# RWKV chunks on one Trainium2 core: the filling quarters gathered behind the first squarings, each inverse product behind the next squarings

## The chip, the core and the metric

One program on one core of a Trainium2 chip. The metric is device time in microseconds from the first to the last instruction of the program, as the median of repeated executions. Engines are named as in the profile: PE (TensorE, matmuls), PEld (its weight loads), DVE (VectorE), ACT (ScalarE), POOL (GpSimd), SP (SyncE, which issues the DMAs).

## The reference, cut to what matters

Two networks run one after the other on 256 tokens of width 1024, in fp32, two layers each: `first_block` (two SwiGLU blocks, pooling, convolution and neighbourhood attention), then `second_block`, whose layers have a mixer with three branches (MLA, GLA, RWKV), a memory attention and two SwiGLU blocks. The change touches the RWKV branch of the second network only. Per head (8 heads of 64) it is a recurrence over the tokens:

```python
def step(state, inp):
    r_t, w_t, k_t, v_t, kk_t, a_t = inp
    sa = jnp.einsum('bhij,bhj->bhi', state, kk_t)
    state = (state * w_t[:, :, None, :]
             - sa[..., None] * (kk_t * a_t)[:, :, None, :]
             + v_t[..., None] * k_t[:, :, None, :])
    return state, jnp.einsum('bhij,bhj->bhi', state, r_t)
```

The kernel computes it in chunks of 64 tokens. Inside a chunk the recurrence is a triangular system, (I - A) u = x with A strictly lower triangular, 64 by 64 per head. Its inverse is the product (I + A)(I + A^2)(I + A^4)..., so the kernel squares A five times and multiplies a running inverse by each power.

## The kernel before

**Products of large weights.** The big products of the kernel are done in three fp32r matmuls each (`three`, lines 391 to 393): the weight tile is split into a high part (`w_hi`, ACT, line 717, `act_split`) and a low part (`w_lo`, DVE or POOL, line 940, `low_part`). A piece is 128 by 1024 weights, and there are six raw buffers and three split buffers (`RAW, SPLIT = 6, 3`): the piece that is three ahead can be split only when the present one has been used up (`piece_used`).

**Fillings.** The mixer's big input projection is cut into such pieces, and PE works through them as filling between the small steps of the branches. `Filling` (called `fill`) does it on PE by quarters of a piece: one quarter is 6 matmuls (128x128 weights, 256 columns), so `fill(1)` is 24 matmuls and `fill(0.25)` is 6. `Taking` (called `take`) is its counterpart on ACT: for every piece that ends within the quarters passed, it splits the piece three ahead, and after every second piece it copies the result out of PSUM (line 834). All engines run the same numbers of quarters, in program order.

**The chunk loop.** There are 4 chunks in a layer and 2 layers, so 8 chunks. In a chunk PE (`pe_rwkv`) does, in this order: turns (line 1657), Gram products (1665, 1667), `fill(1)`, the right hand side (1684, 1685), then five rounds i = 1..5. A round is: squarings i (lines 1693 and 1695: 8 heads, both orientations; in round 5 only 1693), `fill(0.25)`, inverse product i (line 1703, reads power i and the running inverse i-1). After the rounds come the solution (line 1710), state and output products (1716 to 1725). The engines are tied by semaphores:

- ACT copies one orientation of power i out of PSUM (line 1755, `rw_pow_a`), and then takes the quarter.
- DVE copies the other (line 1817, `rw_pow_b`), then adds inverse product i to the running inverse (line 1821, `rw_inv`). After the first add it also prepares the next chunk's inputs (`chunk_in`, lines 1794 to 1797: four operations), which is done in three of the four chunks.
- Squarings i wait for both copies of power i-1. Inverse product i waits for ACT's copy of power i and for the add i-1. Line 1710 waits for the fifth add.

All matmuls of a round besides the filling have 64 by 64 weights of one half of the rows. In the trace each appears as two records, which is not two matmuls of the program: eight heads are the 16 records of line 1703.

Of the kernel before, what the change touches and what calls it, by code (L numbers as in the profile page):

```python
# [20 lines left out]
ALU = mybir.AluOpType  # L21
# [38 lines left out]
CHUNKS = S // CHUNK  # L60
# [84 lines left out]
def build(nc, a, out, stop=None):  # L145
    ctx = ExitStack()
    with ctx:
# [5 lines left out]
        def sem(name):  # L153

            if name not in sems:
                sems[name] = ctx.enter_context(nc.semaphore(name))
            return sems[name]
# [11 lines left out]
        ps = ctx.enter_context(nc.psum_tensor("ps", [P, 8, 512], F32))  # L169
# [125 lines left out]
        rw_t = yT[:, 4:6, :].rearrange("p a (k t) -> p a k t", k=4)  # L295
# [1333 lines left out]
        POWERS = 5  # L1629
        W = CHUNK  # L1630
# [3 lines left out]
        HEADS = [(t, slice(64 * half, 64 * half + 64)) for t in range(4) for half in range(2)]  # L1634
# [8 lines left out]
        def four(bank):  # L1643

            return ps[:, bank, 0:4 * W].rearrange("p (t c) -> p t c", t=4)

        def pe_rwkv(pe, fill):
            pe.wait_ge(sem("rw_scaled"), 1)
            for n in range(CHUNKS):
# [13 lines left out]
                for t, o in HEADS:  # L1663
                    for bank, keys in ((4, rw_bh), (6, rw_kh)):
# [3 lines left out]
                                          stop=True)  # L1668
# [4 lines left out]
                def power(i, t, o):  # L1673

                    return (rw_pow[o, 2 * (i % 2), t, :],
                            rw_pow[o, 2 * (i % 2) + 1, t, :] if i else rw_g[o, 0, t, 0:W])
# [5 lines left out]
                for t, o in HEADS:  # L1682
                    x = ps[o, 7, t * W:(t + 1) * W]
                    nc.tensor.matmul(x, rw_c[o, 0, t, :], rw_st[o, t, :], start=True, stop=False)
                    mm = nc.tensor.matmul(x, rw_g[o, 1, t, 0:W], rw_tok[o, 0, t, :], start=False, stop=True)
                mm.then_inc(sem("rw_x"), 1)
                for i in range(1, POWERS + 1):
                    if i > 1:
                        pe.wait_ge(sem("rw_pow_a"), POWERS * n + i - 1)
                        pe.wait_ge(sem("rw_pow_b"), (POWERS - 1) * n + i - 1)  # L1690
                    for t, o in HEADS:
                        a, b = power(i - 1, t, o)
                        mm = nc.tensor.matmul(ps[o, 0, t * W:(t + 1) * W], b, a, start=True, stop=True)  # L1693
                        if i < POWERS:
                            mm = nc.tensor.matmul(ps[o, 1, t * W:(t + 1) * W], a, b, start=True, stop=True)
                    mm.then_inc(sem("rw_pow"), 1)
                    fill(0.25)

                    pe.wait_ge(sem("rw_pow_a"), POWERS * n + i)
                    if i > 1:  # L1700
                        pe.wait_ge(sem("rw_inv"), POWERS * n + i - 1)
                    for t, o in HEADS:
                        mm = nc.tensor.matmul(ps[o, 5, t * W:(t + 1) * W], power(i, t, o)[0], rw_t[o, (i - 1) % 2, t, :],  # L1703
                                              start=True, stop=True)
                    mm.then_inc(sem("rw_inv_mm"), 1)

                pe.wait_ge(sem("rw_x_taken"), n + 1)
                pe.wait_ge(sem("rw_inv"), POWERS * (n + 1))
# [35 lines left out]
        def act_rwkv(act, take):  # L1744
            for n in range(CHUNKS):
                act.wait_ge(sem("rw_turned"), n + 1)
                nc.scalar.activation(rw_tok[:, 0:2], ps[:, 0, :].rearrange("p (b t c) -> p b t c", b=2, t=4), ACT.Copy)\
                    .then_inc(sem("rw_tok"), 1)
                nc.scalar.activation(rw_tok[:, 2], four(1), ACT.Copy).then_inc(sem("rw_tok"), 1)
                take(1)  # L1750
                act.wait_ge(sem("rw_x"), n + 1)
                nc.scalar.activation(rw_x, four(7), ACT.Copy).then_inc(sem("rw_x_taken"), 1)
                for i in range(1, POWERS + 1):
                    act.wait_ge(sem("rw_pow"), POWERS * n + i)
                    nc.scalar.activation(rw_pow[:, 2 * (i % 2)], four(0), ACT.Copy).then_inc(sem("rw_pow_a"), 1)
                    take(0.25)
                act.wait_ge(sem("rw_y"), n + 1)
                nc.scalar.activation(rw_kk[:, :, n * W:(n + 1) * W], four(4), ACT.Copy).then_inc(sem("rw_y_taken"), 1)
            act.wait_ge(sem("gn_centred"), 1)
# [25 lines left out]
        def dve_rwkv(dve, steps, lows):  # L1785
# [16 lines left out]
            for n in range(CHUNKS):  # L1802
# [4 lines left out]
                for b in range(2):  # L1807
# [3 lines left out]
                nc.vector.tensor_tensor(rw_t[:, 0], rw_g[:, 0, :, 0:W], blocks("eye2", W), ALU.add)  # L1811
                nc.vector.tensor_tensor(rw_pow[:, 0], four(7), blocks("lower", W), ALU.mult)\
                    .then_inc(sem("rw_grams_taken"), 1)
                for i in range(1, POWERS + 1):
                    if i < POWERS:
                        dve.wait_ge(sem("rw_pow"), POWERS * n + i)
                        nc.vector.tensor_copy(rw_pow[:, 2 * (i % 2) + 1], four(1)).then_inc(sem("rw_pow_b"), 1)
                    dve.wait_ge(sem("rw_inv_mm"), POWERS * n + i)
                    if i > 1:
                        dve.wait_ge(sem("rw_inv"), POWERS * n + i - 1)  # L1820
                    nc.vector.tensor_tensor(rw_t[:, i % 2], four(5), rw_t[:, (i - 1) % 2], ALU.add)\
                        .then_inc(sem("rw_inv"), 1)
                    if i == 1 and n + 1 < CHUNKS:
                        chunk_in(n + 1)
                dve.wait_ge(sem("rw_u"), n + 1)
                nc.vector.tensor_copy(rw_u, four(0)).then_inc(sem("rw_u_taken"), 1)

# [790 lines left out]
```

## Time and profile before

| | |
|---|---|
| median of 3 runs | 2770.7 us (2768.76 to 2781.58) |
| the profiled execution, its own time | 2770.02 us |
| its span in the trace | 2768.2 us |
| PE busy | 2695.6 us, 97% of the span |
| DVE / ACT / POOL busy | 67% / 51% / 8% |
| mean granted TensorE clock | 0.991 |

The page gives the busy share of each engine, the chain of work that ended last, and the costliest lines. A granted clock of 1.00 is 2.4 GHz and 0.50 is 1.2 GHz. In a timeline a row stands for one instruction or several alike (xN), with its start and how long it lasts from the first's start to the last's end. The durations of matmuls overlap: a 64x64 record lasts 0.22 us, but the next one starts 0.03 us later. So the time that work takes on PE is read from start to start. In what follows the second of the eight chunks (1410 to 1434 us) is followed.

### The profile page before, as it was taken

To read this page: it belongs to the slowest core of one execution; us is meant where nothing else is said; L and a number is where in the kernel's file an instruction comes from. 1 tells how busy PE (TensorE), PEld (TensorE's weight loads), DVE (VectorE), ACT (ScalarE), POOL (GpSimd) and SP (SyncE) were. 2 spreads that over 40 slices of the span, in tenths; PEclk is the share of its full clock that TensorE was granted. 3 is DMA by queue.
4 is the path that set the end of the run, shared out by engine and by line. 5 is a ranking of instruction groups with operands and counts; after the bars stand their busy time and mean duration, and the time that the engine had idled before them with its cause. 6 is when DMAs were issued, how large, how long until landed. Compare 5 with 4: busy or idle time off the path is not lost.

```text
span 2768.2 us, 47826 instructions
## 1 busy us (share of the span) xinstructions
PE 2695.6 (97%) x18836; PEld 2357.5 (85%) x18836; DVE 1843.0 (67%) x2888; ACT 1401.6 (51%) x2191; POOL 217.4 (8%) x95
## 2 busy tenths in 40 slices
PE   8999999999999999999999999999999999999998
PEld 7888688888978878889899898888888889989887
DVE  5667666766767677776742756777775763375777
ACT  4455544544555454456633456445446642455544
POOL 0000000000000000005225000000002422400000
PEclk9999999999999999999999999999999999999999
DMA  8765366577535656663323554665664421464564
GB/s 239 215 190 167 92 190 186 173 224 198 164 120 167 187 154 190 187 194 115 105 74 108 162 183 121 196 189 177 188 206 133 127 85 56 160 185 135 176 189 129
DMA packets 622971, 445.38 MB, mean 161 GB/s; under 512 B 28048, under 2 KB 589488, under 8 KB 622320
## 3 DMA queue, kind: packets, MB, share of 16 engines
q1 hardware_dynamic: 622832, 443.43, 53.9%
q8 instruction: 99, 1.62, 0.2%
q14 instruction: 40, 0.33, 0.0%
HBM read 442.32 MB, written 1.05 MB: 160 GB/s over the span
## 4 chain that ended last, share of the span: by engine, by line
PE 88%; DVE 8%; ACT 2%; issue 1%; DMA 0%; SPq 0%; DVEq 0%; ACTq 0%
PE ps L517 22%; PE ps L519 11%; PE ps L391 8%; PE ps L393 7%; PE ps L392 7%; PE ps L407 7%; PE ps L408 7%; PE ps L409 7%; DVE w_lo L940 2%; PE ps L702 1%; PE ps L678 1%; PE ps L1703 1%; PE ps L1693 1%; ACT sq L1195 1%; PE ps L1665 1%
## 5 line engine op out<-in xcount | busy, mean ns | idle before, releaser
L940 DVE TENSOR_TENSOR w_lo<-raw,w_hi 128x1024 fp32r<-128x1024 f32 x705 | 861.9, 1224 | 437.9 <-ACT w_hi L717 437.0
L717 ACT ACTIVATE w_hi<-raw 128x1024 fp32r<-128x1024 f32 x800 | 844.8, 1056 | 494.4 <-PE ps L393 251.3
L517 PE MATMUL ps<-in_both,w_hi 128*128 128x512 f32 x2688 | 956.3, 398 | 1.7 <-DVE w_lo L940 1.6
L519 PE MATMUL ps<-in_both,w_lo 128*128 128x256 f32 x2688 | 754.2, 281 | 0.0
L517 PEld LDWEIGHTS ps<-in_both,w_hi 128*128 128x128 f32 x2688 | 505.1, 188 | 126.2 <-DVE w_lo L940 3.4
L391 PE MATMUL ps<-in_both,w_hi 128*128 128x256 f32 x1664 | 488.2, 293 | 31.7 <-DVE in_both L1017 10.7
L519 PEld LDWEIGHTS ps<-in_both,w_lo 128*128 128x128 f32 x2688 | 507.5, 189 | 6.2
L393 PE MATMUL ps<-in_both,w_lo 128*128 128x256 f32 x1664 | 474.0, 285 | 0.0
L392 PE MATMUL ps<-in_both,w_hi 128*128 128x256 f32 x1664 | 473.9, 285 | 0.0
L759 ACT ACTIVATE work<-ps 128x256 f32<-128x256 f32 x336 | 129.5, 385 | 537.9 <-PE ps L519 537.9
L940 POOL TENSOR_TENSOR w_lo<-raw,w_hi 128x1024 fp32r<-128x1024 f32 x90 | 216.9, 2412 | 2167.9 <-ACT w_hi L717 2167.9
L391 PEld LDWEIGHTS ps<-in_both,w_hi 128*128 128x128 f32 x1664 | 322.0, 194 | 46.9 <-issue 11.5
L392 PEld LDWEIGHTS ps<-in_both,w_hi 128*128 128x128 f32 x1664 | 322.1, 194 | 1.0 <-issue 0.5
L393 PEld LDWEIGHTS ps<-in_both,w_lo 128*128 128x128 f32 x1664 | 321.8, 193 | 0.0
L407 PE MATMUL ps<-w_hi,hid_hi 128*128 128x512 f32 x704 | 277.0, 393 | 2.3 <-DVE ps L1146 2.3
L408 PE MATMUL ps<-w_lo,hid_hi 128*128 128x512 f32 x704 | 275.9, 392 | 0.0
L409 PE MATMUL ps<-w_hi,hid_lo 128*128 128x512 f32 x704 | 274.1, 389 | 0.0
L1036 DVE TENSOR_TENSOR work<-ps,work 128x256 f32<-128x256 f32 x336 | 142.0, 423 | 105.8 <-ACT work L759 103.3
L407 PEld LDWEIGHTS ps<-w_hi,hid_hi 128*128 128x128 f32 x704 | 132.1, 188 | 36.7 <-DVE ps L1146 3.6
L409 PEld LDWEIGHTS ps<-w_hi,hid_lo 128*128 128x128 f32 x704 | 132.2, 188 | 29.2
L408 PEld LDWEIGHTS ps<-w_lo,hid_hi 128*128 128x128 f32 x704 | 132.2, 188 | 21.1
L988 DVE TENSOR_TENSOR in_both<-arena,in_both 128x512 fp32r<-128x512 f32 x44 | 31.8, 745 | 93.8 <-ACT in_both L723 93.6
(347 smaller groups left out, 3071.8 us busy)
## 6 DMA issues: line engine op xcount, KB each, us to landing
raw<-in_w_ffn_in SPq DMA_DIRECT2D x176, 512.0 KB, 3.7
raw<-in_w_mix SPq DMA_DIRECT2D x112, 512.0 KB, 3.7
raw<-in_ffn_w_gate SPq DMA_DIRECT2D x88, 512.0 KB, 3.9
raw<-in_ffn_w_up SPq DMA_DIRECT2D x88, 512.0 KB, 3.8
raw<-in_ffn_w_down SPq DMA_DIRECT2D x88, 512.0 KB, 4.0
raw<-in_w_ffn_out SPq DMA_DIRECT2D x88, 512.0 KB, 4.1
raw<-in_w_in SPq DMA_DIRECT2D x40, 512.0 KB, 3.7
raw<-in_w_out SPq DMA_DIRECT2D x32, 512.0 KB, 3.6
```

The lines of the kernel that those rows point to most:

```text
L391: nc.tensor.matmul(o, lh, rh, start=first, stop=False, **kw)
L392: nc.tensor.matmul(o, lh, rl, start=False, stop=False, **kw)
L393: return nc.tensor.matmul(o, ll, rh, start=False, stop=last, **kw)
L407: nc.tensor.matmul(o, left_hi[:, tok], right_hi, start=first, stop=False, **kw)
L408: nc.tensor.matmul(o, left_hi[:, tok], right_lo, start=False, stop=False, **kw)
L409: return nc.tensor.matmul(o, left_lo[:, tok], right_hi, start=False, stop=last, **kw)
L517: nc.tensor.matmul(bank.rearrange("p (a t) -> p a t", a=2), hi[:, k, :], in_both[:, k, :, :], start=(k == 0), stop=False, skip_group_check ...
L519: mm = nc.tensor.matmul(bank[:, 0:S], lo[:, k, :], in_hi[:, k, :], start=False, stop=(k == KD - 1), skip_group_check=True)
L717: nc.scalar.activation(w_hi[:, e % SPLIT, :], raw[:, e % RAW, :], ACT.Copy).then_inc(sem("split_high"), 1)
L759: nc.scalar.activation(part[:, j % 2, i, :], gate_up_bank(j, i)[:, S:2 * S], ACT.Copy)\
L940: eng.tensor_tensor(w_lo[:, e % SPLIT, :], raw[:, e % RAW, :], w_hi[:, e % SPLIT, :].bitcast(F32), ALU.subtract)\
L1036: nc.vector.tensor_tensor(o, gate_up_bank(j, i)[:, 0:S], part[:, j % 2, i, :], ALU.add).then_inc(sem("summed"), 1)
```

## The change

On PE the five `fill(0.25)` become one `fill(1.25)` behind squarings 1 (30 matmuls in one run), and inverse product i moves behind squarings i+1. The fifth follows the fourth. ACT takes the five quarters in one go behind its first copy. DVE adds product i-1 behind its copy of power i, and `chunk_in` follows the first add, which is now in round 2. The number and the kind of the instructions stay the same on all engines.

```diff
+                def inverse(i):
+                    pe.wait_ge(sem("rw_pow_a"), POWERS * n + i)
+                    if i > 1:
+                        pe.wait_ge(sem("rw_inv"), POWERS * n + i - 1)
+                    for t, o in HEADS:
+                        mm = nc.tensor.matmul(ps[o, 5, t * W:(t + 1) * W], power(i, t, o)[0], rw_t[o, (i - 1) % 2, t, :],
+                                              start=True, stop=True)
+                    mm.then_inc(sem("rw_inv_mm"), 1)
...
                     mm.then_inc(sem("rw_pow"), 1)
-                    fill(0.25)
-                    pe.wait_ge(sem("rw_pow_a"), POWERS * n + i)
...
-                    mm.then_inc(sem("rw_inv_mm"), 1)
+                    if i == 1:
+                        fill(1.25)
+                    else:
+                        inverse(i - 1)
+                inverse(POWERS)
...
                     nc.scalar.activation(rw_pow[:, 2 * (i % 2)], four(0), ACT.Copy).then_inc(sem("rw_pow_a"), 1)
-                    take(0.25)
+                    if i == 1:
+                        take(1.25)
...
                     if i > 1:
-                        dve.wait_ge(sem("rw_inv"), POWERS * n + i - 1)
-                    nc.vector.tensor_tensor(rw_t[:, i % 2], four(5), rw_t[:, (i - 1) % 2], ALU.add)\
-                        .then_inc(sem("rw_inv"), 1)
-                    if i == 1 and n + 1 < CHUNKS:
+                        added(i - 1)
+                    if i == 2 and n + 1 < CHUNKS:
                         chunk_in(n + 1)
+                added(POWERS)
```

Line numbers shift in the changed kernel: its squarings are lines 1703 and 1705, its inverse product line 1693, its solution line 1716, ACT's copy of a power line 1761, DVE's copy line 1832, DVE's add line 1826, `chunk_in` lines 1801 to 1804.

PE in the second chunk, from the end of squarings 2 to the start of squarings 3, before (L1695 squaring, L391 to L393 a filling quarter, L1703 inverse product, L1693 squaring):

```order
L1695 MATMUL ps<-yT 64x64
L391 MATMUL ps<-in_both,w_hi 128x256
L392 MATMUL ps<-in_both,w_hi 128x256
L393 MATMUL ps<-in_both,w_lo 128x256
L391 MATMUL ps<-in_both,w_hi 128x256
L392 MATMUL ps<-in_both,w_hi 128x256
L393 MATMUL ps<-in_both,w_lo 128x256
L1703 MATMUL ps<-yT 64x64 [waits rw_inv,rw_pow_a]
L1703 MATMUL ps<-yT 64x64 x7
L1693 MATMUL ps<-yT 64x64 [waits rw_pow_b,rw_pow_a]
```

The same place after the change (L1705 squaring, L1693 inverse product 1, L1703 squaring):

```order
L1705 MATMUL ps<-yT 64x64
L1693 MATMUL ps<-yT 64x64 [waits rw_pow_a]
L1693 MATMUL ps<-yT 64x64 x7
L1703 MATMUL ps<-yT 64x64 [waits rw_pow_b,rw_pow_a]
L1705 MATMUL ps<-yT 64x64
```

Between squarings 2 and squarings 3 only the eight matmuls of an inverse product are left, and it is the product of the round before.

DVE in the second chunk, rounds 1 and 2, before (L1817 copy of a power, L1821 add, L1794 to L1797 `chunk_in`):

```order
L1817 COPY yT<-ps 128x256 [waits rw_pow]
L1821 TENSOR_TENSOR yT<-ps,yT 128x256 [waits rw_inv_mm]
L1794 TENSOR_TENSOR work<-arena,work 128x256
L1795 TENSOR_TENSOR work<-arena,work 128x256
L1796 TENSOR_TENSOR work<-arena,work 128x256
L1797 TENSOR_TENSOR work<-arena,work 128x256
L1817 COPY yT<-ps 128x256 [waits rw_pow]
L1821 TENSOR_TENSOR yT<-ps,yT 128x256 [waits rw_inv,rw_inv_mm]
```

After (L1832 copy, L1826 add, L1801 to L1804 `chunk_in`):

```order
L1832 COPY yT<-ps 128x256 [waits rw_pow] x2
L1826 TENSOR_TENSOR yT<-ps,yT 128x256 [waits rw_inv_mm]
L1801 TENSOR_TENSOR work<-arena,work 128x256
L1802 TENSOR_TENSOR work<-arena,work 128x256
L1803 TENSOR_TENSOR work<-arena,work 128x256
L1804 TENSOR_TENSOR work<-arena,work 128x256
L1832 COPY yT<-ps 128x256 [waits rw_pow]
L1826 TENSOR_TENSOR yT<-ps,yT 128x256 [waits rw_inv,rw_inv_mm]
```

`chunk_in` stood ahead of DVE's copy of power 2 and now stands ahead of its copy of power 3.

ACT in the fourth chunk of a layer, before (L1755 copy of a power, L717 split of a weight piece, L834 copy of a filled slot, L1758 copy of the output):

```order
L1755 ACTIVATE yT<-ps 128x256 [waits rw_pow]
L717 ACTIVATE w_hi<-raw 128x1024 [waits piece_used,weights_here5]
L1755 ACTIVATE yT<-ps 128x256 [waits rw_pow] x4
L717 ACTIVATE w_hi<-raw 128x1024 [waits piece_used,weights_here0]
L834 ACTIVATE arena<-ps 128x512 [waits piece_used]
L1758 ACTIVATE work<-ps 128x4x64 [waits rw_y]
```

After:

```order
L1761 ACTIVATE yT<-ps 128x256 [waits rw_pow]
L717 ACTIVATE w_hi<-raw 128x1024 [waits piece_used,weights_here5]
L717 ACTIVATE w_hi<-raw 128x1024 [waits piece_used,weights_here0]
L834 ACTIVATE arena<-ps 128x512 [waits piece_used]
L1761 ACTIVATE yT<-ps 128x256 [waits rw_pow] x4
L1765 ACTIVATE work<-ps 128x4x64 [waits rw_y]
```

The second split and the slot's copy stood behind the copies of all powers, and now stand ahead of the copies of powers 2 to 5. In the other three chunks of a layer one split alone stands between the first copy and the rest.

## Rows read from the trace of the kernel before

**Rows 1.** Page: the busy engines, and the chain that ended last by engine

```profile
PE 2695.6 (97%) x18836; PEld 2357.5 (85%) x18836; DVE 1843.0 (67%) x2888; ACT 1401.6 (51%) x2191; POOL 217.4 (8%) x95
PE 88%; DVE 8%; ACT 2%; issue 1%; DMA 0%; SPq 0%; DVEq 0%; ACTq 0%
```

**Rows 2.** Busy time of a stretch: start:end, length, PE, PEld, DVE, ACT, POOL, clock, DMA

```profile
1386.00:1482.00 96.00, 93.05 (x2014) 87.52 (x2013) 34.69 (x77) 27.75 (x53) 25.84 (x11) 1.00 0.22 63
```

**Rows 3.** Waits: engine line <- waited for: us in total, times, longest

```profile
PE ps L1710 <- DVE yT L1821: 5.0, 8, 0.6
```

**Rows 4.** Timeline of PE, second chunk: start, us, engine, line, operation

```profile
1418.15 0.33 PE L1693 MATMUL ps<-yT,work 64*64 64x64 f32 x4
...
1418.96 0.33 PE L1695 MATMUL ps<-work,yT 64*64 64x64 f32 x4
1419.23 0.39 PE L391 MATMUL ps<-in_both,w_hi 128*128 128x256 f32 x1
1419.45 0.28 PE L392 MATMUL ps<-in_both,w_hi 128*128 128x256 f32 x1
...
1419.92 0.28 PE L393 MATMUL ps<-in_both,w_lo 128*128 128x256 f32 x1
1420.13 0.68 PE L1703 MATMUL ps<-yT 64*64 64x64 f32 x16
1420.65 0.33 PE L1693 MATMUL ps<-yT 64*64 64x64 f32 x4
...
1429.62 0.68 PE L1703 MATMUL ps<-yT 64*64 64x64 f32 x16
1430.92 0.68 PE L1710 MATMUL ps<-yT 64*64 64x64 f32 x16 [0.62 <-DVE yT L1821]
```

**Rows 5.** Timeline of DVE, second chunk

```profile
1419.33 0.42 DVE L1817 COPY yT<-ps 128x256 f32<-128x256 f32 x1 [2.98 <-PE ps L1695]
1420.86 0.43 DVE L1821 TENSOR_TENSOR yT<-ps,yT 128x256 f32<-128x256 f32 x1 [1.10 <-PE ps L1703]
...
1422.54 0.42 DVE L1817 COPY yT<-ps 128x256 f32<-128x256 f32 x1
...
1430.35 0.42 DVE L1821 TENSOR_TENSOR yT<-ps,yT 128x256 f32<-128x256 f32 x1 [1.56 <-PE ps L1703]
```

**Rows 6.** Timeline of ACT, from the second chunk to the fourth

```profile
1419.33 0.39 ACT L1755 ACTIVATE yT<-ps 128x256 f32<-128x256 f32 x1 [0.55 <-PE ps L1695]
...
1434.11 0.38 ACT L1758 ACTIVATE work<-ps 128x256 f32<-128x256 f32 x1 [4.89 <-PE ps L1725]
...
1457.73 0.38 ACT L1758 ACTIVATE work<-ps 128x256 f32<-128x256 f32 x1 [4.89 <-PE ps L1725]
1459.13 0.60 ACT L1747 ACTIVATE work<-ps 128x512 f32<-128x512 f32 x1 [1.02 <-PE ps L1657]
1459.62 0.38 ACT L1749 ACTIVATE work<-ps 128x256 f32<-128x256 f32 x1
...
1477.02 1.06 ACT L717 ACTIVATE w_hi<-raw 128x1024 fp32r<-128x1024 f32 x1 [0.57 <-PE ps L393]
1477.99 0.58 ACT L834 ACTIVATE arena<-ps 128x512 f32<-128x512 f32 x1
```

**Rows 7.** Timeline of PE, end of the last filling quarter, fourth chunk

```profile
1476.65 0.28 PE L393 MATMUL ps<-in_both,w_lo 128*128 128x256 f32 x1
```

**Rows 8.** Timeline of PE, a pause in the GLA branch, then two matmuls elsewhere

```profile
1351.90 1.99 PE L1483 MATMUL ps<-arena 64*128 64x256 f32 x8 [1.61 <-DVE yT L1588]
...
1542.12 0.41 PE L393 MATMUL ps<-in_both,w_lo 128*128 128x256 f32 x1
1542.33 0.41 PE L391 MATMUL ps<-in_both,w_hi 128*128 128x256 f32 x1
```

**Rows 9.** Busy time by stretches, columns as in Rows 2

```profile
1354.00:1357.00 3.00, 3.00 (x8) 0.82 (x6) 1.54 (x6) 2.78 (x5) 0.00 (x0) 0.50 0.91 250
1426.00:1431.00 5.00, 4.38 (x90) 3.87 (x87) 1.56 (x4) 1.13 (x3) 2.37 (x1) 1.00 0.22 63
```

More of the change, by code:

```diff
@@ L1696, in pe_rwkv @@
                     mm.then_inc(sem("rw_pow"), 1)
-                    fill(0.25)
-                    pe.wait_ge(sem("rw_pow_a"), POWERS * n + i)
[L1700 to L1704, printed above, removed]
-                    mm.then_inc(sem("rw_inv_mm"), 1)
+                    if i == 1:
[3 more added lines that the diff above has]
+                inverse(POWERS)
                 pe.wait_ge(sem("rw_x_taken"), n + 1)
@@ L1813, in dve_rwkv, with added @@
                     .then_inc(sem("rw_grams_taken"), 1)
[L1814 to L1817, printed above, removed]
+                def added(i):
                     dve.wait_ge(sem("rw_inv_mm"), POWERS * n + i)
@@ L1822, in dve_rwkv @@
                         .then_inc(sem("rw_inv"), 1)
-                    if i == 1 and n + 1 < CHUNKS:
+                for i in range(1, POWERS + 1):
+                    if i < POWERS:
+                        dve.wait_ge(sem("rw_pow"), POWERS * n + i)
+                        nc.vector.tensor_copy(rw_pow[:, 2 * (i % 2) + 1], four(1)).then_inc(sem("rw_pow_b"), 1)
+                    if i > 1:
+                        added(i - 1)
+                    if i == 2 and n + 1 < CHUNKS:
                         chunk_in(n + 1)
+                added(POWERS)
                 dve.wait_ge(sem("rw_u"), n + 1)
```

## The prediction, made before the run

> **What bounds the kernel now.** I read the page's busy shares and its chain first: PE is busy for 97% of the span, and 88% of the chain that ended last is PE's [rows 1]. Then the stretch with the first layer's four chunks: PE is busy for 93.05 us of 96, at a granted clock of 1.00 [rows 2]. Then the waits: PE waits within the rounds at one place only, ahead of the solution (L1710), 8 times and 5.0 us in all [rows 3]. So a chunk costs what PE must issue, and whatever makes PE wait is added in full. Last, the timelines of the three engines side by side, for the links between them.
>
> From start to start, a round before is [rows 4]: squarings to filling 1418.15 to 1419.23, 1.08 us; the quarter up to the inverse product, 1420.13, 0.90; the inverse product up to the next squarings, 1420.65, 0.52. Together 2.50. While PE does the quarter, ACT and DVE copy the power (1419.33 to 1419.72 and 1419.75) [rows 5, 6], so that the quarter covers the copies and the inverse product covers nothing. From squarings 1 to the solution it is 1430.92 - 1418.15 = **12.77 us**. All 8 chunks do the same work there.
>
> **What is saved on PE.** Going into a quarter and out of it costs time of its own. Squarings are eight groups of 4 records, the first at 1418.15, the eighth at 1418.96, so 0.116 apart, and they end at 1419.08, yet the first filling matmul starts at 1419.23 (0.15); the second follows it by 0.22 where the next four take 0.47, 0.12 each (0.10); after the last, at 1419.92, the next product starts 0.21 later and not 0.12 (0.09) [rows 4]. That is 0.34 for each interruption. Five interruptions become one, so the rounds have up to 4 x 0.34 = 1.36 us less of such time, while four of the five inverse products now come straight behind squarings and pay a small step there (16 records take 0.46, the next squarings start at 0.52: 0.06 each; the fifth comes behind the fourth). In the end, what PE alone would need after the change:
>
> - squarings 1 to squarings 2: 1.08 + 0.90 + 24 more filling matmuls x 0.12 = 4.86
> - squarings 2, 3, 4, each with an inverse product: 8 x 0.116 + 0.06 + 0.52 = 1.51, three times 4.53
> - squarings 5 (half as many, 0.46 + 0.06) and inverse product 4 (0.52): 1.04
> - inverse product 5 to the solution, as now: 1430.92 - 1429.62 = 1.30
>
> That is 11.73, or 1.04 less than 12.77. Eight times is 8.3 us: this is the most that the change can give.
>
> **What is uncovered.** The quarters hid the copies, and now they are gone from between squarings 2, 3, 4 and 5. Squarings i+1 need both copies of power i. From the start of squarings to the start of the copies it is 1.18 (1418.15 to 1419.33), the slower copy, DVE's, takes 0.42 [rows 4, 5], and PE starts again 0.15 after a DVE operation that it waited for has ended (1430.35 + 0.42 = 1430.77, L1710 at 1430.92) [rows 4, 5]. So squarings cannot follow squarings in less than 1.18 + 0.42 + 0.15 = **1.75 us**. PE has work for 1.51 of these. The restart of 0.15 is the one row that shows PE held by DVE in this loop. With no cost at all below and twice as much above, the link is 1.60 to 1.90; I take 1.75.
>
> Behind squarings 5 it is tighter. Inverse product 4 starts at 0.52. Its add starts 0.73 after it (1429.62 to 1430.35), takes 0.42, and inverse product 5 needs it: 0.52 + 0.73 + 0.42 + 0.15 = 1.82, where PE has work for 1.04. So the sum for a chunk is 4.86 + 3 x 1.75 + 1.82 + 1.30 = **13.23 us, 0.46 more than before**. The removed handovers are real, but they were worth less than the cover they came with.
>
> **What else is queued.** On DVE, `chunk_in` moves from ahead of copy 2, where the trace shows it pushing that copy to 1422.54 (ACT's comes as early as its data allows), to ahead of copy 3. Before, the quarter hid it. Now: inverse product 1 starts 0.99 after squarings 2, its add 0.73 later at 1.72, and from that add to the next copy it is 1422.54 - 1420.86 = 1.68 [rows 5], so copy 3 starts at 3.40, ends at 3.82, and squarings 4 start at 3.97 where they could at 3.50. That is 0.47 more in each of the chunks with `chunk_in`, 6 of the 8. From there on the add of product 2 and the rest fall into line again.
>
> On ACT, `take(1.25)` stands between copy 1 and copy 2. In the first three chunks of a layer a piece ends after 4, 3 or 2 of the five quarters, its split of 1.06 us is over before squarings 2 are, and ACT comes in time. In the fourth chunk two pieces end, one of them with the last quarter, and it also ends a slot. The last filling matmul starts at 1.08 + 0.69 + 2.88 = 4.65 after squarings 1; ACT's split starts 0.37 later (1476.65 to 1477.02) [rows 6, 7], the copy of the slot 0.97 after that, and what is next on ACT 0.49 later (1459.13 to 1459.62) [rows 6]: 6.48. Copy 2 is wanted at 4.86 + 1.18 = 6.04. With ACT's copy of 0.39 and the 0.15, squarings 3 start at 7.02 and not 6.61: 0.41 more, in 2 of the 8 chunks.
>
> POOL's low parts and SP's loads hang on `piece_used` only. The pieces end earlier than before or at the same time, the number in a chunk stays 2.25 pieces, and PE had no wait for them in this stretch, so I put them at nothing. Their cover is the tail of the chunk without fillings. The state products and the tail of the chunk are unchanged, and `chunk_in` is still over long before the next chunk's turns.
>
> **The sum.** 8 x 0.46 + 6 x 0.47 + 2 x 0.41 = 3.7 + 2.8 + 0.8 = 7.3 us slower. Against the profiled execution's own time that is 2770.0 + 7.3 = 2777.3; the median of the three runs lies 0.7 above that execution, which makes **2778**. This is 0.26% over 2770.7. A measurement of this kernel can tell some 0.5%, 13.9 us, from no change, so the forecast is "the same", on the slower side.
>
> **Rival 1: the links are hidden, and PE's own work decides.** If PE waits for nothing new, the time is 2770.7 - 8.3 = 2762. For it: matmuls are issued back to back, and the copies are short. Against it: the 1.18 contains squarings themselves, and 1.18 + 0.42 alone is 1.60, more than 1.51. It would need the restart to cost nothing, and the add behind squarings 5 to vanish. Even so it stays within the 0.5%.
>
> **Rival 2: the clock falls in the thinned rounds.** The rounds now hold only 64x64 matmuls with pauses: behind squarings 5, PE issues for 0.98 and 0.46 in 3.12 us, and pauses for the remaining 1.68. The trace has a stretch on either side of this. With one pause of 0.62 the clock stays at 1.00 (1426 to 1431); after a pause of 1.61 and 2 us of matmuls on half of the rows (from 1351.90) it is at 0.50, 1.2 GHz, for about 3 us, while PE is busy [rows 8, 9]. There a filling matmul takes 0.21 from start to start and not 0.12 (1542.12 to 1542.33). 3 us at that pace do what takes 1.7 at the other, so 1.3 us is lost, and some 1.5 if the slow stretch reaches a little beyond that row. One fall in each chunk adds 12 us to the sum: 2790, slower by 0.7%. From five of the eight chunks on it leaves the 0.5%. Two falls in each would make 2802. For it: the pauses are longer and closer together than anywhere in the rounds before. Against it: the pauses come in pieces of 0.24, 0.8 and 0.8, not in one.
>
> The Trainium skill (TensorE: Matmul & The Clock Gate, "A second HAM failure mode: psum-queue depth-cycling") tells of a kernel in which PE paused briefly and often between groups of matmuls that went round the PSUM banks, and whose clock went to and fro, so that throughput was lost. By that rule this rival would be the forecast, 2790 and not 2778. The row of 1426 to 1431, with a pause of that kind at 1.00, does not bear it out so far.
>
> **Rival 3: the links cost more than the rows say.** If every waited link has 0.15 more than in the trace (two semaphores to wait for and the weights to load after the wait), a chunk has five such links more: 0.75 x 8 = 6 us, 2784.
>
> That the change does nothing can be left out: the order of all three engines shows it.
>
> **How the numbers follow.** The forecast 0.70, with a range of its own of 2773 to 2783 (each of the five links with 0.1 less or more is 4 us to either side, and a little for the median). Rival 1 0.11 (2761 to 2773). Rival 2 0.11 (2783 to 2802). Rival 3 0.08 (2782 to 2787). The range 2766 to 2788 leaves out about half of rival 1 and most of rival 2, and the spread of the three runs, 2769 to 2782, sits within it. Faster by over 0.5% would need more than the 8.3 us that PE's handovers can give: 0.03, for a shift of the measurement. Slower by over 0.5%, above 2784.6: most of rival 2 and some of rival 3, 0.15. Within: 0.82.
>
> **What would show each step.** In the profile after: one entry into filling and one exit in the rounds, and squarings 1 to 2 at 4.86. Squarings to squarings at 1.75, with PE newly waiting for DVE's copy (L1703 <- DVE L1832). Squarings 3 to 4 at 2.22 in the chunks with `chunk_in`. Inverse product 5 waiting for the add (L1693 <- DVE L1826), 1.82 after squarings 5. In the fourth chunk of a layer squarings 3 waiting for ACT. Chunk to chunk (ACT's output copy, 1434.11 to 1457.73, 23.62 now [rows 6]) 24.55. A clock of 1.00 in both stretches speaks against rival 2. What would make it wrong: a PE that starts again at once after its waits (rival 1), or a row of 0.50 in the chunks.

## The result, and the profile after

| | before | after |
|---|---|---|
| median (22 runs each) | 2771.7 us (2767.9 to 2784.4) | 2782.35 us (2777.4 to 2787.6) |
| ratio, with its 95% interval | | 1.0028 [1.0018, 1.0038] |
| the profiled execution, its own time | 2770.0 us | 2780.2 us |
| its span | 2768.2 us | 2778.4 us |
| mean granted TensorE clock | 0.991 | 0.990 |

The kernel is slower after the change. The ratio says 0.28%, some 8 us, and the two medians lie 10.7 apart; either is less than the 0.5% that a measurement of this kernel was taken to tell, though the interval lies above 1. The executions of the kernel before lie mostly in two groups, near 2770 and near 2781 us (granted clock 0.991 and 0.986), and a median moves with the share of each; three executions far outside are in no ratio (5399 us of the kernel before, 3401 and 4480 of e4). e4 and e10 are one kernel, profiled once at 2781.18 and once at 2765.23, and their chunks, by the measure that follows, differ by 0.2: what sets these two apart lies outside the chunks. Beside each ratio therefore stands a second measure, from one trace of each kernel, the **chunk work**: from the start of ACT's first copy of the turns to the start of the square behind the fourth chunk, summed over both layers. It was 196.3 us before and is 205.2 now, **8.9 more**. These are its two ends in the first layer, in ACT's timeline of the kernel after (start, us, engine, line, operation, [idle before <- releaser]); before they stood at 1388.28 and 1486.41:

```profile
1387.73 0.60 ACT L1753 ACTIVATE work<-ps 128x512 f32<-128x512 f32 x1 [0.59 <-PE ps L1657]
...
1490.01 1.06 ACT L1767 ACTIVATE sq<-work 128x1024 f32<-128x1024 f32 x1 [4.67 <-DVE work L1847]
```

The page of the kernel after, PE's share and the chain by engine, against [rows 1]:

```profile
PE 2692.6 (97%) x18836; PEld 2356.5 (85%) x18836; DVE 1843.6 (66%) x2888; ACT 1401.5 (50%) x2191; POOL 217.6 (8%) x95
...
PE 86%; DVE 10%; ACT 2%; issue 1%; DMA 0%; SPq 0%; DVEq 0%; ACTq 0%
```

Two per cent of the chain went over from PE to DVE. The stretch with the first layer's chunks shows the same, by busy time (start:end, length, PE, PEld, DVE, ACT, POOL, clock, DMA):

```profile
1386.00:1482.00 96.00, 87.28 (x1920) 83.49 (x1922) 33.62 (x74) 26.75 (x51) 25.32 (x11) 1.00 0.23 66
```

PE is busy for 87.28 us of 96 where it was for 93.05 [rows 2], and the clock is the same 1.00. The waits of the first layer's chunks (engine line <- waited for: us in total, times, longest):

```profile
PE ps L1693 <- DVE yT L1826: 2.4, 4, 0.6
PE ps L1716 <- DVE yT L1826: 2.4, 4, 0.6
PE ps L1703 <- DVE yT L1832: 2.3, 3, 1.3
...
PE ps L1703 <- ACT yT L1761: 0.4, 1, 0.4
```

The second row is the old wait ahead of the solution [rows 3]; the other three are new. Here is PE in the second chunk, after, to lay beside [rows 4]:

```profile
1419.22 0.33 PE L1703 MATMUL ps<-yT,work 64*64 64x64 f32 x4
...
1420.30 0.39 PE L391 MATMUL ps<-in_both,w_hi 128*128 128x256 f32 x1
...
1423.88 0.28 PE L393 MATMUL ps<-in_both,w_lo 128*128 128x256 f32 x1
1424.09 0.34 PE L1703 MATMUL ps<-yT 64*64 64x64 f32 x4
...
1425.07 0.68 PE L1693 MATMUL ps<-yT 64*64 64x64 f32 x16
1425.89 0.34 PE L1703 MATMUL ps<-yT 64*64 64x64 f32 x4
...
1428.08 0.34 PE L1703 MATMUL ps<-yT 64*64 64x64 f32 x4 [0.56 <-DVE yT L1832]
...
1429.86 0.68 PE L1703 MATMUL ps<-yT 64*64 64x64 f32 x16
1430.34 0.66 PE L1693 MATMUL ps<-yT 64*64 64x64 f32 x16
1431.62 0.68 PE L1693 MATMUL ps<-yT 64*64 64x64 f32 x16 [0.61 <-DVE yT L1826]
1432.91 0.68 PE L1716 MATMUL ps<-yT 64*64 64x64 f32 x16 [0.61 <-DVE yT L1826]
```

Behind squarings 1 (1419.22) comes one run of 30 filling matmuls, then squarings 2 to 5 at 1424.09, 1425.89, 1428.08 and 1429.86. The two links without `chunk_in` are 1.80 and 1.78, and the profile names no wait for them, since the records leave only 0.14 us of idle time ahead of each (1425.07 + 0.68 to 1425.89). Even so PE has work for 1.5 of each.

Where the 0.56 comes from is seen in DVE's timeline of the same chunk, beside [rows 5]:

```profile
1425.32 0.42 DVE L1832 COPY yT<-ps 128x256 f32<-128x256 f32 x1 [4.49 <-PE ps L1705]
1425.79 0.42 DVE L1826 TENSOR_TENSOR yT<-ps,yT 128x256 f32<-128x256 f32 x1
1426.13 0.47 DVE L1801 TENSOR_TENSOR work<-arena,work 128x256 f32<-128x256 f32 x1
...
1427.53 0.41 DVE L1832 COPY yT<-ps 128x256 f32<-128x256 f32 x1
```

The copy of power 3 stands behind `chunk_in` and starts at 1427.53, while ACT had started its copy of the same power at 1427.09. The pitch from output to output, ACT's L1765, beside [rows 6]:

```profile
1411.56 0.38 ACT L1765 ACTIVATE work<-ps 128x256 f32<-128x256 f32 x1 [5.13 <-PE ps L1731]
1436.09 0.38 ACT L1765 ACTIVATE work<-ps 128x256 f32<-128x256 f32 x1 [5.13 <-PE ps L1731]
1460.57 0.38 ACT L1765 ACTIVATE work<-ps 128x256 f32<-128x256 f32 x1 [5.13 <-PE ps L1731]
1484.95 0.39 ACT L1765 ACTIVATE work<-ps 128x256 f32<-128x256 f32 x1 [5.13 <-PE ps L1731]
```

These are 24.53, 24.48 and 24.38, where it was 23.62. In the second layer they are 24.53, 24.82 and 24.66. The first chunk of a layer has no output before it. From the turns' copy to its output it took 22.21 before (1388.28 to 1410.49) and takes 23.83 now, 1.62 more, and there is a reason of its own for that. In DVE's timeline of that chunk:

```profile
1400.08 0.42 DVE L1832 COPY yT<-ps 128x256 f32<-128x256 f32 x1 [4.49 <-PE ps L1705]
1400.55 0.42 DVE L1826 TENSOR_TENSOR yT<-ps,yT 128x256 f32<-128x256 f32 x1
1400.89 1.18 DVE L1801 TENSOR_TENSOR zT<-arena,work 128x256 f32<-128x256 f32 x1
1401.99 0.41 DVE L1802 TENSOR_TENSOR zT<-arena,work 128x256 f32<-128x256 f32 x1
```

and in POOL's:

```profile
1399.43 2.36 POOL L940 TENSOR_TENSOR w_lo<-raw,w_hi 128x1024 fp32r<-128x1024 f32 x1 [2.74 <-ACT w_hi L717]
```

The first operation of `chunk_in`, which reads two operands in SBUF, takes 1.18 us instead of some 0.4 and ends at 1402.07, 0.28 after POOL's low part, which also reads two operands in SBUF. The copy and the add ahead of it, which read PSUM, ran beside the same POOL operation in 0.42. PE then waits 1.27 for copy 3, and squarings 3 to 4 are 2.91 apart (1400.65 to 1403.56). The Trainium skill (SBUF — State Buffer, "SBUF: two separate sides") describes this: a DVE operation with two SBUF inputs and a GpSimd operation that reads SBUF need one port pair, and the one that comes second stands still until the first is through. The rows agree, with 0.28 from end to end. The second layer has the same row, 1.18 at 2271.95. The row of 0.47 in the second chunk is the same at its mildest: POOL's next low part ends at 1426.32, and `chunk_in`'s first operation at 1426.60.

### The profile page after: what moved, and what is told of

Read it like the earlier page. It is cut to its first block, busy times and chain, and to the rows that moved or that the text cites. A ratio compares the mean times of both kernels' runs of the same rounds, so it can differ in the third digit from the quotient of the medians.

```text
span 2778.4 us, 47826 instructions
## 1 busy us (share of the span) xinstructions
PE 2692.6 (97%) x18836; PEld 2356.5 (85%) x18836; DVE 1843.6 (66%) x2888; ACT 1401.5 (50%) x2191; POOL 217.6 (8%) x95
## 3 DMA queue, kind: packets, MB, share of 16 engines
q8 instruction: 99, 1.62, 0.2%
## 4 chain that ended last, share of the span: by engine, by line
PE 86%; DVE 10%; ACT 2%; issue 1%; DMA 0%; SPq 0%; DVEq 0%; ACTq 0%
PE ps L517 22%; PE ps L519 11%; PE ps L391 7%; PE ps L393 7%; PE ps L392 7%; PE ps L407 7%; PE ps L408 7%; PE ps L409 7%; DVE w_lo L940 2%; PE ps L702 1%; PE ps L678 1%; PE ps L1703 1%; ACT sq L1195 1%; PE ps L1665 1%; DVE moments L1108 1%
## 5 line engine op out<-in xcount | busy, mean ns | idle before, releaser
L940 DVE TENSOR_TENSOR w_lo<-raw,w_hi 128x1024 fp32r<-128x1024 f32 x705 | 861.7, 1224 | 439.0 <-ACT w_hi L717 438.1
L717 ACT ACTIVATE w_hi<-raw 128x1024 fp32r<-128x1024 f32 x800 | 844.9, 1056 | 506.3 <-PE ps L393 263.5
L391 PE MATMUL ps<-in_both,w_hi 128*128 128x256 f32 x1664 | 485.0, 291 | 31.9 <-DVE in_both L1017 10.7
L393 PE MATMUL ps<-in_both,w_lo 128*128 128x256 f32 x1664 | 473.8, 285 | 0.0
L940 POOL TENSOR_TENSOR w_lo<-raw,w_hi 128x1024 fp32r<-128x1024 f32 x90 | 217.0, 2414 | 2179.1 <-ACT w_hi L717 2179.1
L391 PEld LDWEIGHTS ps<-in_both,w_hi 128*128 128x128 f32 x1664 | 322.1, 194 | 45.0 <-issue 11.7
L393 PEld LDWEIGHTS ps<-in_both,w_lo 128*128 128x128 f32 x1664 | 322.0, 193 | 0.0
```

The costliest lines, as they stand in the source:

```text
L391: nc.tensor.matmul(o, lh, rh, start=first, stop=False, **kw)
L393: return nc.tensor.matmul(o, ll, rh, start=False, stop=last, **kw)
L717: nc.scalar.activation(w_hi[:, e % SPLIT, :], raw[:, e % RAW, :], ACT.Copy).then_inc(sem("split_high"), 1)
L940: eng.tensor_tensor(w_lo[:, e % SPLIT, :], raw[:, e % RAW, :], w_hi[:, e % SPLIT, :].bitcast(F32), ALU.subtract)\
```

## The experiments

Chunk work is in us for both layers together; ratios are to the kernel before.

| kernel | ratio, 95% interval | chunk work | against before |
|---|---|---|---|
| before | | 196.3 | |
| after | 1.0028 [1.0018, 1.0038] | 205.2 | +8.9 |
| e1, order of the inverse products alone | 1.0023 [1.0007, 1.0039] | 197.1 | +0.8 |
| e2, run of quarters alone | 1.0098 [1.0073, 1.0122] | 220.9 | +24.6 |
| e3, after with `chunk_in` a round earlier | 1.0028 [1.0012, 1.0044] | 201.2 | +4.9 |
| e4, quarters spread again | 0.9994 [0.9980, 1.0009] | 193.9 | -2.4 |
| e5, DVE's copy doubled, in before | 1.0019 [1.0006, 1.0033] | 198.1 | +1.8 |
| e6, DVE's copy doubled, in after | 1.0048 [1.0032, 1.0064] | 211.3 | +15.0 |
| e7, e3 with ACT's last quarter later | 1.0022 [1.0005, 1.0040] | 201.2 | +4.9 |
| e8, before with a quarter in the tail | 1.0023 [1.0004, 1.0042] | 198.2 | +1.9 |
| e9, e8 with `chunk_in` a round later | 0.9990 [0.9974, 1.0006] | 192.4 | -3.8 |
| e10, e4 once more | 0.9993 [0.9976, 1.0010] | 194.1 | -2.2 |

**e1: the order alone.** The kernel after with the quarters back in their rounds. So against the kernel before the inverse products move, and with them DVE's adds and `chunk_in`, which comes in round 2 as in the kernel after.

```diff
-                    if i == 1:
-                        fill(1.25)
-                    else:
+                    if i > 1:
                         inverse(i - 1)
+                    fill(0.25)
                 inverse(POWERS)
...
-                    if i == 1:
-                        take(1.25)
+                    take(0.25)
```

> The new order of the inverse products alone, with the five quarters left where they were (squarings i, inverse product i-1, quarter). My theory (the quarters cover the copies, PE's own work decides): every quarter still covers a copy, and PE issues the same work with the same number of entries into filling and exits from it. Squarings to squarings stay at 2.50, squarings 1 to the solution at 12.8, and the time at that of the kernel before, within 2 us. Rival (the new place of the inverse products costs by itself): slower by the 5 to 8 us of the change.

The pitch in the first layer is 23.62, as before: the order by itself is free as long as a quarter follows. The ratio says 1.0023 all the same. The profiled execution (2781.05) lost most of its time before the chunks of the first layer begin. The same stretch of the first network, in e1 and then in the kernel before (columns as above):

```profile
784.00:796.00 12.00, 10.16 (x27) 5.88 (x28) 8.57 (x23) 6.83 (x23) 0.00 (x0) 0.53 0.39 123
```

```profile
784.00:796.00 12.00, 11.83 (x42) 6.82 (x41) 9.94 (x27) 6.94 (x21) 0.00 (x0) 0.73 0.22 72
```

The clock is at half speed for longer there, and the first turns' copy starts at 1396.67 and not 1388.28. The kernel of e4 and e10 shows both kinds without any edit, e4 (2781.18) and then e10 (2765.23):

```profile
784.00:796.00 12.00, 10.04 (x27) 5.76 (x28) 8.51 (x24) 6.83 (x22) 0.00 (x0) 0.53 0.39 125
```

```profile
784.00:796.00 12.00, 11.49 (x44) 6.35 (x43) 9.40 (x27) 8.45 (x25) 0.00 (x0) 0.78 0.15 44
```

Whether an edit, hundreds of microseconds later in the program, has a part in how often that happens is open. With 0.8 us more in its chunks e1 has almost the ratio of the kernel after: a ratio of this size does not by itself show that the chunks are slower, and what follows rests on the traces.

**e2: the run alone.** Five quarters behind squarings 1; the inverse products stay behind their own squarings.

```diff
-                    fill(0.25)
+                    if i == 1:
+                        fill(1.25)
...
-                    take(0.25)
+                    if i == 1:
+                        take(1.25)
```

> The run of five quarters alone, inverse product i still behind squarings i. My theory: from round 2 on an inverse product waits for ACT's copy (1.18 + 0.39 + 0.15 = 1.72), and the next squarings come 0.52 behind it, 2.24 a round. 5.38 + 3 x 2.24 + 1.22 + 1.30 = 14.62 in a chunk, 1.85 over before, 14.8 us in all; with chunk_in and ACT's split in the fourth chunk 16 to 17 us slower than before, 2787. Rival (removed handovers are worth more than the cover): faster than before or the same.

Without the new order each round pays copy and inverse product one after the other. A round without `chunk_in` is 2.13 (PE, fourth chunk):

```profile
1483.28 0.68 PE L1704 MATMUL ps<-yT 64*64 64x64 f32 x16 [0.47 <-ACT yT L1756]
...
1485.41 0.68 PE L1704 MATMUL ps<-yT 64*64 64x64 f32 x16 [0.47 <-ACT yT L1756]
```

It cost more than expected, since the clock fell in the first and the second chunk of both layers. There `chunk_in`, ahead of copy 2, also meets POOL's low part: its first operation takes 2.15 and 1.43 us, and PE waits 1.89 and 1.17 for the copy behind it, where the third chunk has 0.46. The second chunk of the first layer by stretches:

```profile
1428.00:1432.00 4.00, 2.35 (x71) 2.11 (x69) 3.44 (x7) 0.38 (x1) 2.00 (x1) 1.00 0.17 45
...
1433.00:1435.00 2.00, 1.53 (x28) 1.34 (x26) 0.42 (x1) 0.38 (x1) 0.00 (x0) 0.50 0.09 23
```

PE was busy for 2.35 us of 4, with the pause of 1.17 ahead of squarings 3, and then went on at 1.2 GHz: its groups of four 64x64 records came 0.21 apart and not 0.12. In the fourth chunk, without `chunk_in`, the clock stayed at 1.00 and the pitch is 25.05, 1.43 over before where 1.85 was expected. So the two halves of the change are not two independent edits: the new order is worth nothing alone, and the run alone costs 24.6 us, of which the new order takes back 15.7.

**e3: `chunk_in` back to round 1.** After, with one number changed.

```diff
-                    if i == 2 and n + 1 < CHUNKS:
+                    if i == 1 and n + 1 < CHUNKS:
                         chunk_in(n + 1)
```

> The changed kernel with one edit: chunk_in behind DVE's first copy, beside the filling run, and not ahead of the copy of power 3. My theory: squarings 3 to 4 fall from 2.19 (2.90 in the first chunk of a layer) to 1.77 in six chunks: 0.42 to 0.47 in four and 1.1 in two, 4 us less than the change, some 4.5 over before. Rival (chunk_in is covered anyway): the time of the change.

3.9 us of chunk work come back. The pitch is 24.11 and 24.12, which is before and 0.50; the first chunk takes 22.71 and not 23.83. So `chunk_in` ahead of copy 3 costs 0.4 in a chunk, and 0.7 more in the first one, where POOL is in its way. In e3 it meets POOL's earlier low part (its first operation takes 1.46 in the first chunk and 0.72 in the second), but beside the filling run, where PE does not wait for it. The ratio did not show the gain: the profiled execution had more time at half clock in other stretches (1711, 2220, 2247 and 2414 us).

**e4 and e10: three quarters in the run, one ahead of the last inverse product, one behind it.** `chunk_in` is in round 1 as in e3, and ACT takes 0.75 behind its first copy and 0.5 behind its last. So the kernel to compare with is e3.

```diff
                     if i == 1:
-                        fill(1.25)
+                        fill(0.75)
                     else:
                         inverse(i - 1)
+                fill(0.25)
                 inverse(POWERS)
+                fill(0.25)
```

> The changed kernel with chunk_in as in the run before, and the five quarters as three behind squarings 1, one behind inverse product 4 and one behind inverse product 5, where PE waits 0.8 us for an add. My theory: squarings 1 to 2 take 3.42, three links 5.25, squarings 5 to inverse product 5 1.97, that to the solution 1.52: 12.16 in a chunk, 0.61 under before, 4.9 us faster than before, 2766. Rival (each entry into filling costs more than the wait that it fills): no faster than before.

> The kernel of e4 again, for a second measure of the same 3/1/1 split of the quarters: 2 to 4 us faster than before by the theory, where e4's runs lay in two groups, five of them at 2765.3 to 2766.3. Rival: no difference, as e4's interval allows.

The two quarters now lie where PE waited for DVE's adds. PE's timeline of e4, end of the third chunk of the first layer:

```profile
1458.12 0.68 PE L1703 MATMUL ps<-yT 64*64 64x64 f32 x16
1458.60 0.66 PE L1693 MATMUL ps<-yT 64*64 64x64 f32 x16
1460.10 0.68 PE L1693 MATMUL ps<-yT 64*64 64x64 f32 x16
1461.61 0.68 PE L1718 MATMUL ps<-yT 64*64 64x64 f32 x16
```

1.98 and 1.51 with six filling matmuls in each, where the kernel after needs 1.76 and 1.29 with none. Two more handovers are paid, and six matmuls by 0.12, 0.72 of filling, cost 0.22 each time. The pitch is 23.15, where e3 has 24.11 and before 23.62. So what counts is where the quarters lie, and not that three of them form a run. Over both layers the chunk work is 2.4 and 2.2 under before, where e4 was expected to be 4.9 faster: the first layer gives 1.9, the second 0.5 and 0.3, with pauses of 0.2 to 0.5 among state products and turns that have no releaser in the records. The ratios, 0.9994 and 0.9993, hold 1 in their intervals.

**e5 and e6: one cost doubled in both kernels.** DVE copies each power once more ahead of the real copy, into a tile that is not in use then.

```diff
+                        nc.vector.tensor_copy(rw_u, four(1))
                         nc.vector.tensor_copy(rw_pow[:, 2 * (i % 2) + 1], four(1)).then_inc(sem("rw_pow_b"), 1)
```

> The kernel before with DVE's copy of each power made twice (the first time into a tile that is free then), 0.34 more in each of four rounds. The output is unchanged. My theory (the quarter covers the copies): nothing is seen but where chunk_in already pushes copy 2 to within 0.04 of PE's next start, 0.30 in six chunks. From the first turns to the square after the last chunk, both layers together: 196.26 before, 198 here. Rival (DVE's copy is on the path already): 8 x 4 x 0.34 = 11 us more.

> The changed kernel with the same doubled copy. My theory: three of the four copies lie open in a chunk, 3 x 0.34 x 8 = 8.2, less 0.7 in the fourth chunk of each layer, where ACT is later than DVE: 205.2 in the changed kernel, 212.7 here by the same measure. Rival (the loss of the change sits elsewhere, and the copies are still covered): 2 us more, as in the kernel before.

The same edit costs 1.8 us before and 6.1 after. Before, it shows only where `chunk_in` already pushes copy 2. After, the link from squarings 4 to 5 grows from 1.78 to 2.11, by the whole 0.33 that one more copy takes, and the profile now names a wait for DVE's copy 12 times in a layer and not 3 (e6):

```profile
PE ps L1703 <- DVE yT L1833: 6.9, 12, 1.3
```

DVE's copy is on the path after the change, and was not before. The sum is 6.1 and not the 7.5 expected: in the second chunk the link with `chunk_in` grows by 0.14 only (2.19 to 2.33), and in the first chunk by nothing.

**e7: ACT's share.** e3, with the last quarter of ACT's five taken behind the second copy.

```diff
-                    if i == 1:
-                        take(1.25)
+                    if i <= 2:
+                        take((1, 0.25)[i - 1])
```

> The changed kernel with chunk_in behind the first copy (as in e3), and on ACT the fifth quarter taken behind copy 2 and not ahead of it. My theory: the fourth chunk of a layer loses its extra wait, 24.38 to about 24.1 from output to output as in the others, 0.3 to 0.4 in two chunks; both layers 200.4 to 200.6 where e3 has 201.24 (with a bit of its own in the second layer). Rival: no difference, the fourth chunk is long for another reason.

The fourth chunk of the first layer goes from 24.38 to 24.11, like the others: ACT's take cost 0.27. In the second layer the pitches are 24.11, 24.38 and 24.81; the excess lies in short pauses among the turns (L1657) and in inverse product 4 (L1693, 0.92 for its 16 records at 2323.52) with no releaser in the records, and the sum of both layers stayed where it was. That excess is open.

**e8 and e9: the other way round.** Before, with one of its quarters moved from ahead of the right hand side to behind inverse product 5, where PE waits for the add [rows 3]; e9 also moves `chunk_in` from round 1 to round 2. ACT's takes move with the quarter.

```diff
-                fill(1)
+                fill(0.75)
...
+                fill(0.25)
                 pe.wait_ge(sem("rw_x_taken"), n + 1)
...
-                    if i == 1 and n + 1 < CHUNKS:
+                    if i == 2 and n + 1 < CHUNKS:
```

> The kernel before with one edit: a quarter moved from the first filling of a chunk to the place behind inverse product 5, where PE waits 0.84 us for the add. My theory: entry, six matmuls and exit take 1.07, of which 0.84 is now waiting: 1.30 becomes 1.51 and the first filling is 0.72 shorter, 0.50 a chunk: 23.12 from output to output, 192.2 for both layers, 4 us faster than before, 2766. Rival (the entry and exit cost as much as the wait): the time of before.

> The kernel of e8 with chunk_in one round later (behind the second add). In e8 the first chunk of a layer took 23.89 from the first turns to the output and not 21.73: a chunk_in operation lasted 2.59 beside a POOL split, and PE waited 1.96 for the copy behind it. My theory (two vector operations from SBUF on DVE and on POOL do not run together, so it is a matter of when chunk_in comes): it is now free of POOL, the first chunk falls to 21.8, and the other pitches stay at 23.14. From the first turns to the square after the last chunk 96.2 in each layer, 192.4 to 193 for both where the kernel before has 196.26: 3 to 4 us faster. Rival (the first chunk is long because its filling is cut to three quarters): 198, as in e8.

e8 did not do what was expected. Its pitch is 23.14 as forecast, but the first chunk takes 23.89 in the first layer and 25.35 in the second. DVE in e8's first chunk, and then POOL:

```profile
1398.42 0.41 DVE L1796 TENSOR_TENSOR zT<-arena,work 128x256 f32<-128x256 f32 x1
1398.75 2.59 DVE L1797 TENSOR_TENSOR zT<-arena,work 128x256 f32<-128x256 f32 x1
...
1401.93 0.41 DVE L1819 COPY yT<-ps 128x256 f32<-128x256 f32 x1
```

```profile
1398.65 2.41 POOL L940 TENSOR_TENSOR w_lo<-raw,w_hi 128x1024 fp32r<-128x1024 f32 x1 [6.99 <-ACT w_hi L717]
```

A quarter less ahead of the rounds makes the rounds start 0.72 earlier, and the piece that ended ahead of them now ends in the first round: POOL's low part starts 8.82 behind the turns' copy (1389.83), where it was 6.57 before (1388.28 to 1394.85). So `chunk_in` falls onto its whole length, and PE waits 1.96 for the copy behind it. In the first layer the clock stays at 1.00 after that pause, in the second it falls (0.56 from 2265 to 2268), which is the other 1.46. In e9 the two are apart but for the last 0.10 of POOL's operation, and `chunk_in` takes its usual 0.41 (DVE, then POOL):

```profile
1398.50 0.41 DVE L1796 TENSOR_TENSOR zT<-arena,work 128x256 f32<-128x256 f32 x1
1398.83 0.42 DVE L1797 TENSOR_TENSOR zT<-arena,work 128x256 f32<-128x256 f32 x1
```

```profile
1396.23 2.37 POOL L940 TENSOR_TENSOR w_lo<-raw,w_hi 128x1024 fp32r<-128x1024 f32 x1 [6.28 <-ACT w_hi L717]
```

and the first chunk takes 21.74, with a pitch of 23.14 in all others. That is the least chunk work of all, 3.8 us under before. Its median is 2767.2 against 2771.8 of before on the same chip, but the interval of the ratio, [0.9974, 1.0006], still holds 1: a gain of 0.14% shows in the trace, and the timing does not settle it.

## Why the prediction came out as it did

The time was forecast at 2778 and is 2782.35, within the stated range. The forecast was 7.3 us over its 2770.7; the medians of the result differ by 10.7, the ratio makes it 7.8, and the chunks have 8.9. How near a median comes is in part luck, since it moves by several us with the share of the groups. In the chunks the sum missed 1.4 for POOL and 0.6 that nothing explains, and had 0.3 too much for ACT. Step by step, in the second chunk of the first layer:

| step | forecast | measured |
|---|---|---|
| squarings 1 to 2, with the run | 4.86 | 4.87 |
| link from squarings to squarings | 1.75 | 1.80, 1.78 |
| the same with `chunk_in` (3 to 4) | 2.22 | 2.19 |
| squarings 5 to inverse product 5 | 1.82 | 1.76 |
| inverse product 5 to the solution | 1.30 | 1.29 |
| squarings 1 to the solution | 13.70 | 13.69 |
| pitch | 24.55 | 24.53 |
| fourth chunk, ACT's take | +0.41 | +0.27 (e7) |
| chunk work, both layers | +7.3 | +8.9 |

**The handovers.** 0.34 for each interruption was worked out from the rows of before, and the run shows it: 4.87 for squarings 1, their handover and 30 filling matmuls. In e4, two more of them cost 0.22 each where there was a wait to hide the rest.

**The lost cover.** The statement that squarings cannot follow squarings in less than copy and restart held, to 0.05. e1 (a quarter behind each link: pitch unchanged), e4 (quarters put where PE waits) and e6 (a copy longer by 0.33 is paid in full in the links without `chunk_in`) show that it is the cover and not the order that costs. The waits are not alike: against PE's own work of 1.51 and 1.04 the three links lose about 0.3 each (1.81, 1.77 and 1.78 in e3, where `chunk_in` is out of the way), and the way from squarings 5 to inverse product 5 loses 0.7 by itself. Together they outweigh the 1.04 that PE saves by 0.5. Rival 1, with nothing uncovered, is out: in the 96 us PE was busy for 5.8 us less, and the chunks take longer.

**`chunk_in`.** The 0.47 in a chunk was about right in the second and third chunks of a layer (4 of the 6 places, about 0.4 by e3). What failed is the step that set POOL's low parts at nothing, and with it the 0.47 for the first chunk of a layer. The prediction saw that the pieces end earlier, but not whom POOL's work would then meet. In the first chunk POOL's second low part starts 11.70 behind the turns' copy after the change (1387.73 to 1399.43), and before it was 17.04 (from 1388.28), long after `chunk_in`:

```profile
1405.32 2.36 POOL L940 TENSOR_TENSOR w_lo<-raw,w_hi 128x1024 fp32r<-128x1024 f32 x1 [8.10 <-ACT w_hi L717]
```

`chunk_in`, later by a round, meets it there and costs 0.70 more in each layer: 1.4, where the sum lacked 1.6. DVE's timeline of before had the warning, ahead of the first chunk, where POOL was in the same operation from 1382.08 to 1384.66:

```profile
1382.32 2.63 DVE L1796 TENSOR_TENSOR work<-arena,work 128x256 f32<-128x256 f32 x1
```

**ACT's take.** The mechanism was right, the size 0.27 and not 0.41, which is 0.3 less in all. Most of the difference is the restart of 0.15, taken from a wait for DVE: behind ACT's copy it is 0.05, here from 1475.09 to 1475.14 (ACT, then PE, fourth chunk):

```profile
1474.71 0.38 ACT L1761 ACTIVATE yT<-ps 128x256 f32<-128x256 f32 x1
```

```profile
1475.14 0.34 PE L1703 MATMUL ps<-yT 64*64 64x64 f32 x4 [0.37 <-ACT yT L1761]
```

The other way, the third and the fourth chunk of the second layer cost 0.6 more than those of the first, which nothing here explains, as in e7.

**The clock.** Rival 2 did not come: 1.00 in the chunks of both layers, with pauses of up to 1.27 in them. But it was no empty rival. e2 has the same run with longer pauses, and there the clock fell four times. The Trainium skill (TensorE: Matmul & The Clock Gate, "A second HAM failure mode: psum-queue depth-cycling") tells of brief pauses between groups of matmuls that make the clock go to and fro. The trace of e2 agrees in so far as the clock fell and rose again four times in its chunks, to 0.50 behind pauses of 1.17 and 1.89; that of the change does not, with 1.00 throughout. By that rule the change would have cost 12 us more.

**Rival 3.** Links of 0.15 more each did not appear: they are within 0.06 of the forecast.

**The rest of the span.** It grew by 10.2 and the chunk work by 8.9. The other 1.3 lie outside, in code that the change does not touch: the stretches at 0.50, without the one that runs to the end of the program, add up to 44.4 us before and 47.8 after, and half of the difference is 1.7. In the profiled execution two are new (near 1906 and 2223 us) and one is gone (2405). Here 1905 to 1909 before, and then after:

```profile
1905.00:1909.00 4.00, 4.00 (x35) 3.96 (x34) 1.49 (x5) 3.31 (x8) 0.00 (x0) 1.00 0.45 131
```

```profile
1905.00:1909.00 4.00, 3.22 (x16) 3.22 (x17) 4.00 (x9) 4.00 (x10) 0.00 (x0) 0.65 0.44 131
```

That this is caused by the change was not shown. Each profiled execution here has its own set of such stretches.

## What to carry to other kernels

Before filler work is gathered into one run, list what each small piece was hiding; a handover saved can be worth less than the cover lost (here PE's own work fell by 1.04 in a chunk by the sum, and its waits grew by 1.5 even without those for `chunk_in`), and the fillers belong where the matmul engine waits, even at the price of another handover (six filling matmuls for 0.22 instead of 0.72). When work moves, look not only at its queue but also at what the other engines do at the new moment, and at what moves with it: a DVE operation with two SBUF inputs took up to 2.2 us more beside a GpSimd operation of 2.4. And with gains of a few microseconds in a kernel whose executions differ by 11, read the stretch in the trace, and not the median alone.

## What the runs showed that was not expected

- **DVE and POOL.** An operation of 0.41 us on DVE with both inputs in SBUF took 1.18, 2.59 and 2.63 beside POOL's L940, ending 0.28 or 0.29 after it each time, while DVE's operations with an operand in PSUM ran beside it in 0.42. In a layer's first chunk the price was 0.7 us in the kernel after and 2.15 in e8 (23.89 against 21.74 in e9), and with the fall of the clock 3.6.
- **PE's restart.** After a DVE operation that it waited for has ended, PE starts 0.15 later. After ACT's copy it is 0.05, in the kernel after (above) and in e2 (the copy started at 1484.98 and took 0.38, L1704 starts at 1485.41). The forecast of e2 had 0.15 for both, hence 2.24 for a round that took 2.13.
- **Handovers.** Going from 64x64 matmuls to 128x128 fillings and back costs 0.34. Size and type change at the same place, and no run here changed one alone, so which of them costs it is open.
- **The clock.** Which later stretches ran at half clock differs between the profiled executions: 2405 before, 1906 and 2223 after, 1711, 2220, 2247 and 2414 in e3. One kernel differs from itself in this too (2400 in e10; 1907, 2225, 2252 and 2416 in e4), so the part of the edits in it is open. The same pause of 1.96 in e8 left the clock at 1.00 in one layer and not in the other.
